# Prompt attention stores undivided halves and the inverses; the output projection adds and divides

### What is the reference?

```python
def fox_block(q, k, v, fq, fk, q_pos, k_pos):
    s = jnp.einsum('bqhd,bkhd->bhqk', q, k) * (HEAD_DIM ** -0.5)
    s = s + jnp.swapaxes(fq, 1, 2)[..., :, None] - jnp.swapaxes(fk, 1, 2)[..., None, :]
    mask = (k_pos[None, :] <= q_pos[:, None])[None, None]
    p = jax.nn.softmax(jnp.where(mask, s, -jnp.inf), axis=-1)
    return jnp.einsum('bhqk,bkhd->bqhd', p.astype(v.dtype), v)
...
    mix = jnp.concatenate([pool_y, att.reshape(B, T, ATT_WIDTH)], axis=-1)   # 256 + 12 heads of 64
    x = x + g1[:, None, :] * (mix @ w_out)
    h2 = modulate(rms_norm(x), sh2, sc2)
    ff = jnp.square(jax.nn.relu(h2 @ w_up)) @ w_down
    return x + g2[:, None, :] * ff, k, v, logf.astype(x.dtype), pool_state
```

### What does the change do?

Attention copies a block's bank of 128 rows out as it is and stores one half to `mixT` and the other to a new tensor `mixL`; it makes the inverses once for each head of 16 query tiles, transposes them and stores them to a new tensor `inv`. The spreading matmul, its pattern, the addition on VectorE and the multiplication on GpSimd are gone from it. The output projection loads, for each prompt tile, the half in `mixL` and the inverses spread over 64 partitions for each head, and GpSimd adds and multiplies. The second tile's load comes behind the weights in the queue. The six pairs of heads are written out, without a loop.

```diff
 def pairs(eng, body):
     n = HEADS // 2
-    body(0, False)
-    with eng.Fori(1, n - 1) as j:
-        body(j, False)
-    body(n - 1, True)
+    for j in range(n):
+        body(j, j == n - 1)
...
         if kt == 0 and not (first and s == 0):
-            yield "divisors", blk - 1, 0
-            yield "sum", blk - 1, 0
-        if kt == 1:
-            if not (first and s == 1):
-                yield "divide", blk - 1, 0
-            yield "inverse", blk, 3
...
-        if kt == (2 if b == 0 else 4):
-            yield "inverse_turn", blk, 0
+            yield "out", blk - 1, 0
         t, head = s % SLOTS, s // SLOTS
+        if t in (SUMS_AT, SUMS_AT + 1):
+            yield "inverse", head, t - SUMS_AT
+        if t == SUMS_AT + 3:
+            yield "inverse_turn", head, 0
...
-                        sp.dma_start(t["mixT"][rows, QB * P * b:QB * P * (b + 1)], out[:, s, :]).then_inc(stored[s], 16)
+                        sp.dma_start(t["mixT"][POOL + HD * h:POOL + HD * (h + 1), cols], out[0:HD, s, :]).then_inc(stored[s], 16)
+                        sp.dma_start(t["mixL"][HD * h:HD * (h + 1), cols], out[HD:P, s, :]).then_inc(stored[s], 16)
+                    elif what == "inverse_turn":
+                        h, e = head_no(j, n), parity(n)
+                        sp.wait_ge(S["invT_ready"], h + 1)
+                        sp.dma_start(t["inv"][h, :].rearrange("(n p) -> n p", p=P), invT[e][:]).then_inc(inv_stored[e], 16)
...
-                        pool.tensor_tensor(out[:, n % 2, :], out[:, n % 2, :], both[:], ALU.mult).then_inc(S["divided"], 1)
...
-                    act.activation(rest[:], ps_o[n % 2][HD:P, :], ACT.Copy).then_inc(S["rest_ready"], 1)
-                elif what == "divide":
...
-                    act.activation(out[:, n % 2, :], ps_x[0:HD, :], ACT.Copy).then_inc(S["divisors_out"], 1)
+                    wait_past(act, stored[n % 2], 32 * (NB * j + n // 2))
+                    act.activation(out[:, n % 2, :], ps_o[n % 2][:], ACT.Copy).then_inc(S["out_ready"], 1)
...
-                    dve.tensor_tensor(both[:], ps_o[n % 2][0:HD, :], rest[:], ALU.add).then_inc(S["summed"], 1)
...
-                    pe.matmul(ps_x[:], ones[:], spread[:].rearrange("r q p -> r (q p)"), start=True, stop=True
-                              ).then_inc(S["divisors"], 1)
+                    pe.transpose(ps_x[0:QT, 0:P], inv[e][:], ident[:]).then_inc(S["inv_turned"], 1)
...
 def out_projection(nc, t, sems, up):
...
+        m2 = [sb("out_m2", [P, AK, P]), w_raw[:, 0, 0:AK * P].rearrange("p (k r) -> p k r", r=P)]
+        iv = [sb("out_iv", [P, AK, P]), w_raw[:, 1, 0:AK * P].rearrange("p (k r) -> p k r", r=P)]
...
                 sp.dma_start(m[k % 2][:], src[:, :, rows(i, k)]).then_inc(m_in[k % 2], 16)
+                if not which(i, k):
+                    if isinstance(i, int) and number(i, k) == 1:
+                        sp.wait_ge(w_ready, KT)
+                    wait_past(sp, m_weighed, number(i, k) - 1)
+                    src = t["mixL"].rearrange("(k p) r -> p k r", p=P)
+                    sp.dma_start(m2[k % 2][:], src[:, :, rows(i, k)]).then_inc(m_in[k % 2], 16)
+                    for e in range(2):
+                        src = t["inv"].rearrange("(a e) s -> e a s", e=2)[e:e + 1, :, rows(i, k)]
+                        sp.dma_start(iv[k % 2][HD * e:HD * (e + 1), :, :], src.broadcast_to([HD, AK, P])).then_inc(m_in[k % 2], 16)
...
             load_x(0, 0)
-            load_mix(0, 1)
             for k in range(2, KT):
                 sp.wait_ge(w_ready, k - 1)
                 sp.dma_start(w_raw[:, k % 2, :], t["w_out"][0, k * P:(k + 1) * P, :]).then_inc(w_in[k % 2], 16)
+            load_mix(0, 1)
...
+            def weigh(i, k):
+                n = number(i, k)
+                if which(i, k):
+                    return
+                att = m[k % 2][:, KT - AK:, :]
+                pool.wait_ge(m_in[k % 2], 64 * (uses(i, k) + 1))
+                pool.tensor_tensor(att, att, m2[k % 2][:], ALU.add).then_inc(m_summed, 1)
+                pool.wait_ge(m_summed, n + 1)
+                pool.tensor_tensor(att, att, iv[k % 2][:], ALU.mult).then_inc(m_weighed, 1)
+            over_tiles(pool, weigh)
...
             def split_mix(i, k):
-                act.wait_ge(m_in[k % 2], 16 * (uses(i, k) + 1))
+                if which(i, k):
+                    act.wait_ge(m_in[k % 2], 64 * uses(i, k) + 16)
+                else:
+                    act.wait_ge(m_weighed, number(i, k) + 1)
```

More of the change, by code:

```diff
@@ L936 @@
 AHEAD = 3
+SUMS_AT = 20
 TURNS_OF = [(b, kt) for b in range(NB) for kt in range(QB * (b + 1))]
@@ L980, in lead_in @@
             yield "rest", n - 1, 0
-            yield "inverse", 0, n - 1
 def exponentials(idx, last):
@@ L1034, in attention_steps @@
     if last:
-        for what in ("divisors", "sum", "divide"):
-            yield what, 2 * NB - 1, 0
+        yield "out", 2 * NB - 1, 0
 def prompt_attention(nc, t, sems):
@@ L1059, in prompt_attention @@
         nmax = sb("a_nmax", [P, QT, QT // QB])
[L1060 to L1069, removed]
+        total = [sb(f"a_total{e}", [P, QT, 2]) for e in range(2)]
+        inv = [sb(f"a_inv{e}", [P, QT]) for e in range(2)]
+        invT = [sb(f"a_invT{e}", [QT, P]) for e in range(2)]
+        out = sb("a_out", [P, 2, QB * P])
         ps_s = [ctx.enter_context(nc.psum_tensor(f"a_pss{i}", [P, WIDE], F32)) for i in range(2)]
@@ L1073, in prompt_attention @@
         ps_x = ctx.enter_context(nc.psum_tensor("a_psx", [P, QB * P], F32))
-        names = ("divisors_out waited rows_in v_in0 v_in1 bias_in0 bias_in1 swapped0 swapped1 made consts ready rows_turned "
-                 "prepared scored chunk_out exped turned hi_ready lo_ready valued inv_chain inv2_ready "
-                 "inv_turned invT_ready spread_ready divisors rest_ready summed divided stored0 stored1").split()
+        names = ("waited rows_in v_in0 v_in1 bias_in0 bias_in1 swapped0 swapped1 made consts ready rows_turned "
+                 "prepared scored chunk_out exped turned hi_ready lo_ready valued totaled inv_ready "
+                 "inv_turned invT_ready inv_stored0 inv_stored1 out_ready stored0 stored1").split()
         S = {n: sems("a_" + n) for n in names}
@@ L1080, in prompt_attention @@
         swapped, stored = [S["swapped0"], S["swapped1"]], [S["stored0"], S["stored1"]]
+        inv_stored = [S["inv_stored0"], S["inv_stored1"]]
         number = lambda j, idx: PAIR * j + idx
@@ L1145, in body @@
                         swap(j, n)
-                    elif what == "divide":
+                    elif what == "out":
                         s = n % 2
-                        sp.wait_ge(S["divided"], block_no(j, n) + 1)
+                        sp.wait_ge(S["out_ready"], block_no(j, n) + 1)
                         h = head_no(j, n // NB) if n >= 0 else 2 * j - 1
-                        rows = bass.ds(POOL + HD * h, HD)
                         b = n % NB
-                        sp.dma_start(t["mixT"][rows, QB * P * b:QB * P * (b + 1)], out[:, s, :]).then_inc(stored[s], 16)
+                        cols = slice(QB * P * b, QB * P * (b + 1))
+                        sp.dma_start(t["mixT"][POOL + HD * h:POOL + HD * (h + 1), cols], out[0:HD, s, :]).then_inc(stored[s], 16)
[4 more added lines that the diff above has]
+                        sp.dma_start(t["inv"][h, :].rearrange("(n p) -> n p", p=P), invT[e][:]).then_inc(inv_stored[e], 16)
             pairs(sp, body)
             for s in range(2):
-                sp.wait_ge(stored[s], 16 * HEADS * NB // 2)
+                sp.wait_ge(stored[s], 32 * HEADS * NB // 2)
+                sp.wait_ge(inv_stored[s], 16 * HEADS // 2)
         @block.gpsimd
@@ L1160, in _ @@
             pool.memset(mask[:], 0.0).then_inc(S["made"], 1)
-            pool.memset(pick[:], 1.0).then_inc(S["made"], 1)
-            pool.wait_ge(S["made"], 3)
+            pool.wait_ge(S["made"], 2)
             pool.affine_select(out=ident[:], in_=ident[:], compare_op=ALU.not_equal, fill=1.0, base=0,
@@ L1167, in _ @@
                                pattern=[[-1, P]], channel_multiplier=1).then_inc(S["consts"], 1)
[L1169 to L1195, removed]
-                        pool.tensor_tensor(out[:, n % 2, :], out[:, n % 2, :], both[:], ALU.mult).then_inc(S["divided"], 1)
-            pairs(pool, body)
         @block.scalar
@@ L1215, in exponential @@
                 p = probs[i // QB][:, i % QB, a:w]
+                e = parity(idx // SLOTS)
+                if i == 0:
+                    wait_past(act, S["totaled"], head_no(j, idx // SLOTS) - 1)
                 act.activation(p, p, ACT.Exp, scale=-1.0, bias=nmax[:, i, c:c + 1],
-                               accum_out=total[:, i, piece:piece + 1]).then_inc(S["exped"], 1)
+                               accum_out=total[e][:, i, piece:piece + 1]).then_inc(S["exped"], 1)
             def high(j, idx):
@@ L1232, in step @@
                     high(j, n)
-                elif what == "sum":
```

(60 more changed lines are left out.)

### What does the profiler show before the change?

The page is one execution under the profiler, slowest core; times in us unless marked ns, Lnnn a source line. Parts: engine busy times, 40 slices in busy tenths (PEclk is TensorE's granted clock), DMA queues, the critical chain, the costliest instruction groups (busy, mean ns, idle before and its releaser), DMA issues. The chain is left out here.

```text
span 3412.1 us, 51098 instructions
## 1 busy us (share of the span) xinstructions
PE 3111.9 (91%) x17260; PEld 2673.5 (78%) x17260; DVE 2066.7 (61%) x3437; ACT 1524.1 (45%) x2561; POOL 260.1 (8%) x263
## 2 busy tenths in 40 slices
PE   3999999568599999999699899999999999999997
PEld 2999999145478788888487799899899888888886
DVE  3655664534289798889466455655655655565554
ACT  2344443023288888888322343333333433333331
POOL 0000000111111111212000000100100100020001
PEclk7999999689699999999899899999999999999999
DMA  5566565899543433431787534543533633253331
GB/s 194 192 219 240 199 229 188 256 294 323 181 107 97 117 87 89 116 79 27 209 225 211 183 126 132 185 134 123 197 123 123 216 99 98 94 174 114 98 98 49
DMA packets 373366, 532.74 MB, mean 156 GB/s; under 512 B 25489, under 2 KB 305561, under 8 KB 366554
## 3 DMA queue, kind: packets, MB, share of 16 engines
q1 hardware_dynamic: 361421, 487.37, 45.6%
q0 software_dynamic: 11808, 43.79, 3.5%
HBM read 410.69 MB, written 107.95 MB: 152 GB/s over the span
## 5 line engine op out<-in xcount | busy, mean ns | idle before, releaser
L2321 PE MATMUL c_psu<-c_hT,c_up_hi 128*128 128x384 f32 (+1 forms) x2560 | 707.2, 357 | 18.4 <-ACTq L2215 18.1
L2321 PEld LDWEIGHTS c_psu<-c_hT,c_up_hi 128*128 128x128 f32 x2560 | 471.8, 188 | 62.9 <-issue 19.4
L2266 DVE TENSOR_TENSOR c_ff<-c_ff,c_psd 128x512 f32<-128x512 f32 x544 | 369.7, 685 | 246.8 <-PE c_psd L2334 244.5
L2321 PE MATMUL c_psu<-c_hT,c_up_lo 128*128 128x384 f32 (+1 forms) x1280 | 456.8, 357 | 0.0
L2207 ACT ACTIVATE c_relu<-c_psu 128x384 f32<-128x384 f32 (+1 forms) x160 | 85.4, 534 | 806.1 <-PE c_psu L2321 805.9
L2334 PE MATMUL c_psd<-c_dn_hi,c_a_hi 128*128 128x512 f32 x1088 | 424.6, 390 | 5.6 <-DVE c_ff L2266 5.6
L2334 PE MATMUL c_psd<-c_dn_hi,c_a_lo 128*128 128x512 f32 x1088 | 425.3, 391 | 0.0
L2334 PE MATMUL c_psd<-c_dn_lo,c_a_hi 128*128 128x512 f32 x1088 | 425.2, 391 | 0.0
L632 PE MATMUL p_psm<-p_whi,p_hT_hi 128*128 128x384 f32 (+1 forms) x952 | 323.4, 340 | 17.0 <-DVE p_wlo L525 10.0
L632 PE MATMUL p_psm<-p_whi,p_hT_lo 128*128 128x384 f32 (+1 forms) x952 | 317.9, 334 | 0.0
L632 PE MATMUL p_psm<-p_wlo,p_hT_hi 128*128 128x384 f32 (+1 forms) x952 | 313.8, 330 | 0.0
(11 more groups left out here) (231 smaller groups left out, 5337.8 us busy)
## 6 DMA issues: line engine op xcount, KB each, us to landing
c_up_raw<-in_w_up_dram SPq DMA_DIRECT2D x80, 1024.0 KB
c_dn_raw<-in_w_down_dram SPq DMA_DIRECT2D x80, 1024.0 KB
p_raw<-in_w_in_dram SPq DMA_DIRECT2D x24, 1536.0 KB, 7.4
s_krows<-in_cache_k_dram SPq DMA_DIRECT2D x16, 1536.0 KB, 6.9
s_vrows<-in_cache_v_dram POOLq DMA_DIRECT2D x16, 1536.0 KB, 7.7
o_wm<-in_w_mod_dram SPq DMA_DIRECT2D x16, 1024.0 KB, 7.4
q_split<-p_split SPq DMA_DIRECT2D x34, 384.0 KB, 2.3
k_split<-p_split SPq DMA_DIRECT2D x34, 384.0 KB, 2.4
```

Of the source, the lines that this page charges most:

```text
L2266: dve.tensor_tensor(out, out, ps_d[bank_of(u, p, wide)][:], ALU.add).then_inc(dn_free, 1)
L2321: done = pe.matmul(ps_u[g][:, 0:rows], w[p][:, k, f], x[:, k, 0:rows], start=begin, stop=end)
```

### How fast was the old version?

| what | before |
|---|---|
| median of the runs | 3416.54 us |
| span of the profiled execution | 3412.1 us |
| TensorE (PE) busy | 3111.9 us, 91% |
| VectorE (DVE) busy | 2066.7 us, 61% |
| ScalarE (ACT) busy | 1524.1 us, 45% |
| GpSimd (POOL) busy | 260.1 us, 8% |
| prompt attention, first to last use of its bank `a_psx` | 906.7 to 1628.9 us |
| output projection, first load to last of `out_m` | 1634.4 to 1839.2 us |

### What was expected?

Attention was taken as bound by TensorE and to gain about 44 us; the output projection, its transfers loaded to 1.05 of capacity, to lose about 29. Net 15 us less: 3400 us, range 3370 to 3425.

### Did it help?

Change in run time: +2.1%.

The changed kernel takes 3485.88 us (median of four runs, 3483.05 to 3498.41), the kernel before 3417.78 us beside it: ratio 1.0212, 95% interval 1.0194 to 1.023. It is about 2% slower. Attention became faster by more than was forecast; the output projection lost much more.

What follows compares the result with a forecast made beforehand.

Steps and rivals of the forecast that it cites:

- at today's cost per byte: Output projection: some 770 KB more per prompt tile, transfer load 1.05 of capacity, 1.2 us more per tile, about 20 us.
- The way to slower that was named: Output projection: added small pieces cost twice today's mean per byte, tile 3 us longer, kernel 3430 us; chance of slower 0.13.
- Hidden by two buffers?: Output projection: GpSimd's two operations per tile, about 1.9 us each, are hidden by two buffers after the first tile.
- The head of the stage: Output projection's start: first tile waits for GpSimd ahead of the weights, second tile's load for all weights; about 9 us.
- Attention: Bound by TensorE; less matmul and transpose work 28 us, written-out loop 13, end of stage 3: gain about 44 us.
- The written-out loop: Attention: removes three or four jumps of 4 to 5 us each by TensorE's missing busy time, 13 us gained.
- 28 had been counted: Attention, TensorE: spreading matmul and 36 of 48 small transposes removed, at most 34 us, counted as 28 for overlap.

Runs made afterwards that it cites:

- run 10: Not a run's label: "run" is a verb here; in the changed kernel a tile's transfers run for 10 us at 303 GB/s, then 8 us at 49 GB/s.

### Why was the prediction wrong?

Forecast were 3400 us with a range of 3370 to 3425: attention 44 us faster, the output projection 29 us slower. The kernel took 3486 us, where the kernel before took 3418.

**The main cause.** For each tile of 128 rows the output projection loads the inverses spread over partitions, so that 64 partitions read the same rows of 512 bytes from memory. Those loads are slow, and everything behind them in the queue waits. With the same inverses stored in 64 copies, so that each partition reads its own bytes, in the same number of packets and bytes, the kernel took 3402.46 us instead of 3485.88. With other rows of the same shape in their place, read without that repetition (the result then lacks the inverses), it took 3400.95 us. So 83 to 85 us are due to the repeated addresses, more than the whole loss of 68 us against the kernel before.

**The step that failed** was the price of the added bytes: "at today's cost per byte", 1.2 us more for each tile, some 20 us in all. The count of bytes was right, and the price held for bytes that are read once: with the repetition removed by other rows, a tile took 12.95 us against 11.8 before, 1.2 us more. That the number is met so closely is in part luck: 5% on 11.8 us, which the sum gives, is 0.6 us, and the rest of the 1.2 was estimate. With the repetition a tile took 18.2 us, 6.4 more. The sum took the mean over transfers that each read their own rows and applied it to one that reads the same rows 64 times. In the changed kernel a tile's transfers run 10 us at 303 GB/s and then 8 us at 49 GB/s. Those 8 us move 0.39 MB, as many bytes as the inverses of one tile, which at 303 GB/s would take 1.3 us, by an estimate from these two rates.

The kernel before gave no plain warning, for a spread load isn't always slow. Ahead of the tiles that kernel spreads a row of the modulation of 12 KB over 128 partitions, 1536 KB in one load, and behind it eight rows over 16 partitions each. Its stretches with the first and with the others (length, busy by engine, granted clock, mean busy share of the 16 transfer engines, GB/s):

```profile
1660.00:1663.00 3.00, 2.04 (x8) 1.39 (x9) 1.77 (x2) 2.01 (x2) 0.00 (x0) 1.00 1.01 406
1663.00:1675.00 12.00, 12.00 (x54) 9.61 (x52) 0.59 (x1) 0.00 (x0) 0.00 (x0) 1.00 1.03 138
```

The row that 128 partitions read moved 406 GB/s. So it is not repetition by itself that was slow in the changed kernel, but rows of 512 bytes read 64 times each. Why the eight loads over 16 partitions moved only 138 GB/s, no run shows.

How many engines a transfer may use isn't the reason. The Trainium skill, in "DMA: Bandwidth & Descriptors", section "Rules for kernel authors", says that a leading spread of fewer than 16 copies confines a transfer to at most that many engines. Here it is 64 copies, to which that doesn't apply, and the mean busy share of the engines at the head of the stage, 0.82 to 0.84, agrees; the share of 0.40 in the slow stretch of a later tile doesn't tell. The loads with 64 copies in memory have the same 64 partitions in front, and were not slow.

**The way to slower that was named** was near in place and wrong in cause: small pieces at twice the mean price per byte, a tile 3 us longer, 3430 us. Small pieces read once made a tile 1.2 us longer, as forecast; the repetition made it 6.4 us longer.

**Hidden by two buffers?** The forecast had GpSimd's two operations, the addition and the multiplication, cost nothing after the first tiles. Their size was right (1.8 us each by the trace, 1.9 forecast), and with both left out the kernel still took 3480.44 us: some 5 us less, which is within the spread of the runs, while the loads set the pace. Nor is it the order of the issues: with the loads issued a tile earlier the kernel took 3478.17 us and a tile still 17.9. Single issues then took up to 4.7 us in a tile, which fits a queue that waits on itself. The Trainium skill says in "DMA: Bandwidth & Descriptors", section "Queues, rings and completion order", that each transfer engine takes up its descriptors in the order of the queue. The trace agrees: an x tile, which has nothing to do with the inverses, landed 10.9 us after its issue in the changed kernel and 4.3 us before.

**The head of the stage** was put at 9 us, for the first tile's wait and the second tile's load together. From the first load to the split of the fifth tile it was 71.4 us before, 136.6 us with the change, and 99.6 us with the copies. So some 28 us remain without the repetition, three times the forecast: with the copies the first tile's split comes 7.7 us later than before, and the second one's, whose load stands behind all the weights, 18.8 us later. The third to fifth tiles add the rest, 9.4 us. These are readings of two traces; no run moved that load alone.

**Attention** was read rightly and sized too small: 44 us forecast, 41 of them ahead of the end of the stage. The stretch of its values matmuls, which leaves that end out, shrank by 54.6 us, from 670.2 to 615.6. The written-out loop alone took it to 653.9 us, 16.3 us less (13 forecast), and the kernel from 3415.9 to 3397.77 us. The forecast priced a jump by TensorE's missing busy time and left out the clock: in the three stretches of 100 us that hold the jumps it was 0.97, 0.98 and 0.97, and 1.00 with the loop written out, worth at most 8 us by an estimate from these means. The other 38 us go with the work on the inverses and the halves: TensorE was busy for 99% of its stretches without a jump and is for 100% from 1160 us on, and 28 had been counted. The excess may lie in the waits around the small matmuls, which a sum of their lengths leaves out; no run isolates it.

**The balance**, from the traces of the two kernels: 54.6 us gained in attention, 132.5 us lost from its end to channel mixing. Of that loss 84.7 us went with the copies, and 48 us stayed: some 28 at the head, and the rest in the tiles behind it, 13.7 us each, whose transfers, with the engines busy for 98% (1740 to 1820 us), have become the nearer limit. So even with the copies the change gains nothing over the loop: 3402.46 us against 3397.77 for the kernel before with its loop written out and nothing else. What moving the division saved in attention was paid again in the output projection.

Open is why 64 reads of the same 512 bytes are so slow, whether in the memory or in the way that a repeated row is fetched, and how the time grows between one reader and 64 and with the length of the row.

### What carries over to other kernels?

A load that spreads short rows over partitions may not be priced by its bytes: one of 512-byte rows over 64 partitions moved 37 to 49 GB/s here, one of a 12 KB row over 128 moved 406. Look at a transfer of the very shape, its time to landing and the GB/s while it is open, before one is put into a loop. Where the row is small, writing copies once and reading each once cost 12 larger stores here and saved 83 us. And work moved from a stage bound by TensorE to one whose transfer engines are 80% busy is paid in transfers: price the bytes of the stage that receives it first.

### What did the runs show of the hardware that was not expected?

- Transfers that read each row of 512 bytes 64 times moved 37 GB/s with the engines held for 82% (1593 to 1597 us), and 49 GB/s with a share of 0.40 in a later tile; transfers of the same shape that read each row once were part of 240 to 325 GB/s at the head of the stage.
- A row of 12 KB read by 128 partitions moved 406 GB/s in the kernel before.
- A jump of the loop around attention's long body cost TensorE about 3 to 4 us of idle time: the three stretches of 100 us from 1160 to 1460 had 5.1, 3.5 and 3.9 us idle, and 0.9, 0.9 and 0.4 with the loop written out. Behind one such pause of 4.5 us the granted clock stood at 0.50 (1.2 GHz) up to 1192 us, while TensorE worked from 1188 us on.
- Behind pauses of TensorE of 4 to 5 us in each tile the granted clock fell to 0.50 (1.2 GHz) for a few microseconds (1782 to 1784 us, for one), a mean of 0.83 from 1700 to 1740 us where it had been 1.00. No run isolates its price; TensorE still waited for its input at every tile.
